# Branch projections taken into the split fp32r stream of a two-layer hybrid decoder

### Which function is being tuned?

```python
BRANCH_W = 512
D_MODEL = 1024
...
    oa = (rmsnorm(oa, prm['gla_norm'][i]) * jax.nn.silu(heads(gg, GLA_H))).reshape(B_, L, -1)
...
    br = jnp.stack([oa, ob, oc, od], axis=2)
    proj = jnp.einsum('blnv,nvd->blnd', br, prm['w_branch'][i])
    gates = jax.nn.sigmoid(mg.reshape(B_, L, N_BRANCH, D_MODEL))
    out = jnp.sum(gates * proj, axis=2) @ prm['w_out'][i]
```

### What was edited?

The projections' tiles join the split stream. At the end of a mixer ScalarE casts the output to fp32r in two halves, and VectorE subtracts to form the remainder, in two halves as well; both lie in memory laid over the mixer's own set of columns that are no longer used. TensorE then runs three fp32r passes per weight block in place of one fp32 matmul, and finishes both output banks of a tile in its last eight passes. `o_final` now counts four per mixer.

```diff
+LOW0 = [[0, 1, 2, 3], [0, 1, 2, 3], [4, 5, 6, 7], [4, 5, 10, 11]]
...
-SPLIT = [t for t, x in enumerate(PLAIN) if x[0] not in ("br", "pproj")]
+SPLIT = [t for t, x in enumerate(PLAIN) if x[0] != "pproj"]
...
+        def o_high(n, k):
+
+            return split_set[n % 2][:, GATE0[n] + k, 0:TOK]
+
+        def o_low(n, k):
+
+            return split_set[n % 2][:, LOW0[n][k], 0:TOK]
...
-                if kind == "br":
-                    pe.wait_ge(o_final, 4 * L + n + 1)
...
                 elif kind == "br":
+                    high, low = split_weights(t)
                     for o in range(2):
                         bank_is_free(t, o)
                         for k in range(4):
-                            src = zblk(n, OUT0[n] + k)[:, 0:TOK]
-                            last = mm(bank(o)[:, 0:TOK], w[4 * o + k], src, start=k == 0, stop=k == 3)
+                            if b == 0 and o == 0:
+                                pe.wait_ge(o_high_ready, 4 * (4 * L + n) + k + 1)
+                            mm(bank(o)[:, 0:TOK], high[4 * o + k], o_high(n, k), start=k == 0, stop=False)
+                            mm(bank(o)[:, 0:TOK], low[4 * o + k], o_high(n, k), start=False, stop=False)
+                    for o in range(2):
+                        for k in range(4):
+                            if b == 0 and o == 0 and k % 2 == 0:
+                                pe.wait_ge(o_low_ready, 4 * (4 * L + n) + k + 2)
+                            last = mm(bank(o)[:, 0:TOK], high[4 * o + k], o_low(n, k), start=False, stop=k == 3)
                         if o == 0:
                             last.then_inc(branch_ps, 1)
...
             def out_norm(L, n, slot):
...
-                for s in range(slot + 1, NSLOT[n]):
+                fill(L, n, slot + 1)
+                for k in range(0, 4, 2):
+                    act.wait_ge(o_final, 4 * m + k + 2)
+                    A(split_set[n % 2][:, GATE0[n] + k:GATE0[n] + k + 2, 0:TOK], zset[n % 2][:, OUT0[n] + k:OUT0[n] + k + 2, 0:TOK],
+                      ACT.Copy).then_inc(o_high_ready, 2)
+                for s in range(slot + 2, NSLOT[n]):
                     fill(L, n, s)
...
                 if n == SSD:
                     for b in range(4):
                         last = stt(o4[:, b, :], o4[:, b, :], PVc("ssd_norm", b), rs4[:, b // 2, :], ALU.mult, ALU.mult)
+                        if b % 2:
+                            last.then_inc(o_final, 2)
                 else:
-                    last = tt(o4, g4, rs4, ALU.mult)
-                last.then_inc(o_final, 1)
-                dve.wait_ge(o_final, m + 1)
+                    for b in range(0, 4, 2):
+                        tt(o4[:, b:b + 2, :], g4[:, b:b + 2, :], rs4[:, b:b + 2, :], ALU.mult).then_inc(o_final, 2)
                 fill(L, n, slot + 1)
+                for k in range(0, 4, 2):
+                    dve.wait_ge(o_high_ready, 4 * m + k + 2)
+                    lows = slice(LOW0[n][k], LOW0[n][k] + 2)
+                    tt(split_set[n % 2][:, lows, 0:TOK], o4[:, k:k + 2, :],
+                       split_set[n % 2][:, GATE0[n] + k:GATE0[n] + k + 2, 0:TOK].bitcast(F32), ALU.subtract).then_inc(o_low_ready, 2)
                 state(L, n)
```

More of the change, by code:

```diff
@@ L319, in build @@
         ffn_low_ready = semaphore("ffn_low_ready")
+        o_high_ready = semaphore("o_high_ready")
+        o_low_ready = semaphore("o_low_ready")
         params_in = [semaphore(f"params{L}_in") for L in range(DEPTH)]
@@ L413, in build @@
         rt_ready = semaphore("rt_ready")
-        abs_small = semaphore("abs_small")
-        abs_gate = semaphore("abs_gate")
+        abs_ready = semaphore("abs_ready")
         act_step = semaphore("act_step")
@@ L472, in build @@
             ffn_high, ffn_low = [flat(x).rearrange("p (f t) -> p f t", f=NF) for x in (ffn_high_t, ffn_low_t)]
+        with (nc.sbuf_tensor("before_branches", [P, (RING + 2 * MIX_SLOTS) * TILE + 3 * KD * TOK + NMIX], F32),
+              nc.sbuf_tensor("branch_split", [P, 24 * ZW], F32R) as branch_split):
+            split_set = [branch_split[:, 12 * ZW * q:12 * ZW * (q + 1)].rearrange("p (b w) -> p b w", w=ZW) for q in range(2)]
         at = [0]
@@ L783, in stream_tile @@
                     pe.wait_ge(stream_act, taken_before(t, "act"))
-                if kind == "br":
-                    pe.wait_ge(o_final, 4 * L + n + 1)
-                w = weights(x) if kind in ("br", "pproj") else None
+                w = weights(x) if kind == "pproj" else None
                 if kind in ("z", "mg", "pgate", "out"):
@@ L1369, in _ @@
                 gla(L)
-                pe.wait_ge(o_final, 4 * L + 1)
+                pe.wait_ge(o_final, 4 * (4 * L + 1))
                 pe.wait_ge(stream_act, taken_before(T_OF[("z", L, 1, 11)] + 1, "act"))
@@ L1374, in _ @@
                 ssd(L)
-                pe.wait_ge(o_final, 4 * L + 4)
                 for b in range(4):
@@ L1440, in prep @@
                 gab = tmp4.rearrange("p k t -> p (k t)")[:, 0:768].rearrange("p (b c) -> p b c", b=3)
-                act.wait_ge(abs_small, L + 1)
+                act.wait_ge(abs_ready, 2 * L + 1)
                 act.wait_ge(small_in[L], 16 * 4)
@@ L1445, in prep @@
                     A(ab[0:r, bs, 0:4], xs[0:r, bs, 0:4], ACT.Tanh, scale=0.5)
-                act.wait_ge(abs_gate, L + 1)
+                act.wait_ge(abs_ready, 2 * L + 2)
                 for r, bs in pads(0):
@@ L1495, in gate @@
                 if 4 * L + n > 0:
-                    act.wait_ge(o_final, 4 * L + n)
+                    act.wait_ge(o_final, 4 * (4 * L + n))
                 A(gate_of(n), zset[n % 2][:, GATE0[n]:GATE0[n] + 4, 0:TOK], ACT.Tanh).then_inc(gate_tanh, 1)
@@ L1825, in prep @@
                     last = stt(ab[0:r, bs, :], xs[0:r, bs, :], -1.0, xs[0:r, bs, :], ALU.mult, ALU.max)
-                last.then_inc(abs_small, 1)
+                last.then_inc(abs_ready, 1)
                 dve.wait_ge(gk_ps, L + 1)
@@ L1834, in prep @@
                     last = stt(gab[0:r, bs, :], gx[0:r, bs, :], -1.0, gx[0:r, bs, :], ALU.mult, ALU.max)
-                last.then_inc(abs_gate, 1)
+                last.then_inc(abs_ready, 1)
                 dve.wait_ge(logs_ready, L + 1)
```

### Where does the old version spend its time?

How to read it: one execution, slowest core, us unless ns; L and a number is a source line. 1 busy time by engine, 2 the same in 40 slices (tenths; PEclk the granted TensorE clock), 3 DMA queues, 4 the chain that set the end, 5 groups by cost and what they waited for, 6 DMA issues and landing times.

```text
span 2673.2 us, 35430 instructions
## 1 busy us (share of the span) xinstructions
PE 2443.0 (91%) x14018; PEld 2121.4 (79%) x14018; DVE 1649.4 (62%) x1916; ACT 1099.6 (41%) x1298; POOL 189.1 (7%) x249
## 2 busy tenths in 40 slices
PE   8899978889999989899978989799999999999986
PEld 7788958876799978798868876778878788787765
DVE  4443564274655464533663364588898988988965
ACT  3331322123244334322222122166676666666643
POOL 0110201021000000211101111000000000000000
PEclk8988979787899999889889688789999999999988
DMA  5323321020345532233321021198899988988942
GB/s 184 103 90 124 133 71 64 32 107 32 133 159 165 167 131 95 90 119 121 113 79 48 24 108 65 55 374 325 305 347 330 336 318 320 343 327 304 349 163 92
DMA packets 163732, 457.44 MB, mean 171 GB/s; under 512 B 9864, under 2 KB 10410, under 8 KB 161010
## 3 DMA queue, kind: packets, MB, share of 16 engines
q1 hardware_dynamic: 159938, 432.23, 45.8%
q0 software_dynamic: 3632, 22.95, 2.3%
HBM read 444.14 MB, written 11.00 MB: 170 GB/s over the span
## 4 chain that ended last, share of the span: by engine, by line
PE 78%; DVE 14%; issue 4%; ACT 2%; DMA 1%; SPq 0%; DVEq 0%; POOL 0%; ACTq 0%; POOLq 0%
PE ps L763 9%; PE ps L764 9%; PE ps L765 9%; PE ps L1292 4%; DVE weights_low L2303 4%; PE ps L1294 4%; PE ps L1293 4%; PE ps L796 4%; PE ps L1313 3%; PE ps L1312 3%; PE ps L1311 3%; PE ps L997 3%; PE ps L912 2%; PE ps L819 1%; PE ps L938 1%
## 5 line engine op out<-in xcount | busy, mean ns | idle before, releaser
L2303 DVE TENSOR_TENSOR weights_low<-expert_raw,weights_high 128x2048 fp32r<-128x2048 f32 x264 | 604.1, 2291 | 74.2 <-PE ps L1313 49.4
L1646 ACT ACTIVATE weights_high<-expert_raw 128x2048 fp32r<-128x2048 f32 x264 | 506.7, 1919 | 259.5 <-PE ps L1294 166.3
L763 PE MATMUL ps<-u_high,mix_high 128*128 128x288 f32 x1800 | 568.6, 316 | 7.2 <-DVE mixer_memory L1787 4.9
L764 PE MATMUL ps<-u_low,mix_high 128*128 128x288 f32 x1800 | 554.5, 308 | 0.0
L765 PE MATMUL ps<-u_high,mix_low 128*128 128x288 f32 x1800 | 551.4, 306 | 0.0
L1766 DVE TENSOR_TENSOR mix_low<-ring,mix_high 128x1024 fp32r<-128x1024 f32 x254 | 315.9, 1248 | 262.3 <-ACT mix_high L1402 261.2
L763 PEld LDWEIGHTS ps<-u_high,mix_high 128*128 128x128 f32 x1800 | 362.0, 201 | 19.4 <-issue 7.1
L764 PEld LDWEIGHTS ps<-u_low,mix_high 128*128 128x128 f32 x1800 | 362.0, 201 | 0.6
L765 PEld LDWEIGHTS ps<-u_high,mix_low 128*128 128x128 f32 x1800 | 361.6, 201 | 0.0
L1402 ACT ACTIVATE mix_high<-ring 128x1024 fp32r<-128x1024 f32 x254 | 267.3, 1053 | 187.1 <-DMA ring<-in_stream 82.6
L1292 PE MATMUL ps<-weights_high,gathered_high 128*128 128x512 f32 x704 | 279.6, 397 | 1.8 <-DVE gathered_low L2315 1.8
(11 more groups left out here) (389 smaller groups left out, 3359.6 us busy)
## 6 DMA issues: line engine op xcount, KB each, us to landing
expert_raw<-in_stream SPq DMA_DIRECT2D x264, 1024.0 KB, 6.0
ring<-in_stream SPq DMA_DIRECT2D x290, 512.0 KB, 3.3
mixer_memory<-in_state POOLq DMA_DIRECT2D x8, 1024.0 KB, 5.3
state_s<-mixer_memory POOLq DMA_DIRECT2D x8, 1024.0 KB, 4.6
mixer_memory<-in_const POOLq DMA_DIRECT2D x2, 1240.0 KB, 6.0
h<-in_x SPq DMA_DIRECT2D x1, 1152.0 KB, 5.1
y<-arena POOLq DMA_DIRECT2D x1, 1152.0 KB, 4.4
state_p<-mixer_memory POOLq DMA_DIRECT2D x8, 128.0 KB, 4.4
```

Source lines behind the costliest of these rows:

```text
L763: mm(out, high[k], u_high[:, k, :], start=k == 0, stop=False)
L764: mm(out, high[k], u_low[:, k, :], start=False, stop=False)
L1646: A(w_high[:, n % HIGHS], raw[n % RAWS], ACT.Copy).then_inc(w_high_ready, 1)
L2303: tt(w_low[:, n % LOWS], raw[n % RAWS], w_high[:, n % HIGHS].bitcast(F32), ALU.subtract).then_inc(w_low_ready, 1)
```

### How fast was the old version?

| profile before | |
|---|---|
| profiled execution | 2675.27 us, span 2673.2 us |
| TensorE (PE) busy | 2443.0 us (91%) |
| VectorE (DVE) busy | 1649.4 us (62%) |
| ScalarE (ACT) busy | 1099.6 us (41%) |
| the chain of work that ended last | PE 78%, DVE 14%, issue 4%, ACT 2% |
| line 796, branch projections on PE | 512 recorded passes, 136.8 us busy |
| line 1766, low parts of stream tiles on DVE | 254 of 1248 ns |
| line 1402, high parts of stream tiles on ACT | 254 of 1053 ns |

### Faster or slower?

The kernel needs nearly the same time, 0.31% more.

The kernel after took 2685.27 us, the median of 20 executions (2670.94 to 2693.79); the kernel before, run beside it, 2675.43 us (2670.84 to 2683.22, 20 executions). The ratio is 1.0031, with a 95% interval of 1.0017 to 1.0046: the change made the kernel slower by 0.3%. In a second series of ten executions the ratio was 1.0027 (1.0011 to 1.0043).

The account below looks back on a forecast made before the run. The token mixers were taken as bound in turns, by TensorE where filler tiles are dense and by VectorE in the convolution stretches. Minus 12 plus 5 made it 7 us faster: 2669 us, range 2654 to 2684.

Parts of the forecast that it names:

- The gain where TensorE sets the pace: Second mixer and after the fourth: shorter projection passes save 24 us of TensorE in all, half of it, 12 us, reaching the end.
- tile subtractions outside the stretches: Half of the weight-tile subtractions, 1.23 us each, fall into ends of mixers or dense stretches, where VectorE idles.
- two subtractions on the path of each convolution stretch: Each convolution stretch takes two tile subtractions on VectorE's path, 2.5 us; 10 us over four stretches.
- half would vanish in waits: Convolution stretches: half of the 10 us vanishes in VectorE's present waits for the projection halves, leaving plus 5 us.
- The other side: ScalarE delays and the 10 us plus about as much again paid in full, ending at 2684 us; slower by over 0.2%: 0.23.
- The tanh on ScalarE: Part of the slower case: ScalarE's casts delay the tanh that the convolution waits for; no separate size given.
- casts of the mixer outputs: Part of the slower case: ScalarE stands at the mixer output before serving the next filler tiles; no separate size given.

### Why was the prediction wrong?

The prediction was 2669 us, faster by 7: 12 us gained where TensorE sets the pace, 5 us paid in the convolution stretches. The kernel took 2685.27 us against 2675.43, slower by 10. A convolution stretch runs from the end of one mixer's state update to the end of the next mixer's convolution (in GDN with the q and k normalisation behind it); there are four, for GDN and SSD in two layers. To split a weight tile is to cast it on ScalarE to fp32r, the high part, to form the remainder on VectorE, the low part, and to run three short passes in place of one fp32 matmul.

**The main cause.** The second and third branches, whose projections are filler work of the convolution stretches, were split too. That put VectorE's low-part subtractions, and the waits that come with the casts, on the path there, and it cost more than the shorter passes saved elsewhere. With only the first and last branches split, the kernel took 2657.03 us, 17 us faster than before; with all four, 2682.95 us in the same series. The four stretches grew from 199.72 to 217.46 us, and were 198.36 with only the outer branches split, while the rest of the span shrank by 15.8 us. When the low parts of the two inner branches' 16 weight tiles were left out, the stretches fell back to 204.42 us, so these are 13 of the 17.7 us; the kernel then took 2666.44 us, against 2670.94 of the kernel before in that series.

**The gain where TensorE sets the pace was about as large as foreseen.** The step was: 0.09 us per matmul, 24 us of TensorE, half of it on the path, in the second mixer and after the fourth. Passes do start 0.13 us apart, and TensorE was busy 19.3 us less. In two traced executions of the changed kernel 11.3 and 8.3 us came off in these two places, of the 12 foreseen, most of it in the second mixer. The whole time outside the stretches shrank by 15.8 and 10.9 us (2680.3 - 217.69 = 2462.6, against 2473.5), but not by the passes alone: with all the added work kept and the fp32 passes put back it was 5.1 us shorter too (2691.4 - 223.04 = 2468.4). With only the first and last branches split 11.1 us came off in the two places, and 5.1 more in the cores of the GDN mixers, where no projection runs, at a clock of 0.85 in place of 0.83: the 17 us are in part the clock's. That tile subtractions outside the stretches would fall into VectorE's idle time agrees with the traces: leaving out the other 16 as well changed the span by 0.1 us, one trace of each.

**The step that failed: two subtractions on the path of each convolution stretch, 10 us over four, of which half would vanish in waits.** In place of 5 us it measured 17.7 us. Three things were off:

- The count. In the trace each GDN stretch holds four more low-part subtractions than before and each SSD stretch three, not two: those for a branch's first two tiles stand among the fillers that close the mixer before, and VectorE works through them before it begins the convolution. Fourteen of 1.22 us are 17.1 us; 13 us show in the stretches' length. They were put down as falling into "ends of mixers" with idle time to spare.
- The waits. The rows for a convolution stretch came from GDN, and there the waits did take up much of the added work: VectorE's idle time fell from 20.9 and 18.1 us to 17.3 and 16.8, and the two stretches grew by 4.0 us together. In the SSD stretches VectorE had idled for only 6.5 and 7.0 us, and there the waits grew, to 9.5 and 10.6 us, and the two stretches by 13.8. VectorE forms the low part of the tile two ahead before it empties the present tile's banks, so TensorE's longest wait for an emptied bank in the first SSD stretch went from 2.0 to 5.3 us (with those low parts left out it was 2.2 at that place), ScalarE's cast waited up to 7.4 us there for the tile whose slot it needs, and VectorE then waited 2.3 us for the passes, where it had waited 1.4. TensorE's time saved at one clock was spent at the other: its busy time in the four stretches stayed at 145 us, while the granted clock in the SSD stretches fell from 0.95 and 0.91 to 0.88 and 0.79.
- The price of the added work by itself was near three times the 5 us: with all the casts and subtractions kept and fp32 passes put back, the kernel took 2690.26 us, 16 us above the kernel before at the same mean clock. The shorter passes gave back 7 us of that.

**The other side was named and priced.** The strongest way to a slower time, that the 10 us and as much again are paid in full, was put at 2684 us; 2685.27 came. Its reasons held in part. The tanh on ScalarE, which the casts delay, was the smaller share: in the first SSD stretch VectorE waited 1.7 and 0.9 us for it, where it had waited 0.5 us before. ScalarE did stand before its casts of the mixer outputs, for 38.0 us in 12 waits over the whole run; what that cost is not shown.

**What is left open.** The medians (+10 us) are further apart than the first profiled executions (+2 us); a second profiled execution of the changed kernel, of 2682.44 us, has a span 7.1 us above the kernel before, with 18.0 us more in the stretches and 10.9 less elsewhere. Executions of the changed kernel run from 2670.94 us at a mean clock of 0.908 to 2693.79 at 0.898, with a median clock of 0.902 where the kernel before has 0.908. In the SSD stretches the lower clock is not the shorter passes' doing: with the fp32 passes put back it was 0.83 in both. It comes with TensorE's longer waits there; why the changed kernel meets the low clock more often elsewhere is not shown, and the executions near 2692 us were not traced. With the 16 inner low parts left out the SSD stretches were still 8.0 us longer than before (VectorE waited there for tanh and for passes) and the GDN stretches 3.3 us shorter; which of the casts, the slots and the passes does this was not taken apart. Two kernels were not tried: one that empties a tile's banks before it forms the next low part, and one that splits the second branch but not the third.

### What carries over to other kernels?

Trading TensorE time for VectorE and ScalarE work pays only where TensorE sets the pace: sort filler work by the stretch it runs in and change it there alone; here the half of the change that lies elsewhere made the kernel 17 us faster. Stretches of one kind need not have the same room: look at VectorE's idle time in each (some 20 us in a GDN stretch, 7 in an SSD stretch). Count an added operation where it stands in its engine's program order, which may be a stretch before the tile that it serves. An operation put ahead of the one that frees a buffer lengthens the wait of whoever needs that buffer, so idle time seen beside it may be no room for it.

### What did the runs show of the hardware?

The same instructions take different times by when they meet the granted clock. In the changed kernel with the low parts of the two inner branches' 16 weight tiles left out, the GDN mixer's core, from the end of the q and k normalisation to the reciprocal of its output norm, is the same work in both layers; its windows, layer by layer (length, then busy us and instructions of PE, PEld, DVE, ACT and POOL, then the granted clock, DMA share and GB/s):

```profile
373.80:533.90 160.10, 145.11 (x976) 135.35 (x977) 62.41 (x92) 34.87 (x58) 24.58 (x24) 0.86 0.13 43
1346.40:1512.40 166.00, 151.38 (x976) 141.64 (x977) 62.42 (x92) 34.73 (x58) 24.22 (x24) 0.82 0.13 42
```

VectorE's and ScalarE's busy times agree to 0.2 us, TensorE's differ by 6.3 us, and the clock is 0.86 against 0.82. With only the first and last branches split the same stretch of the first layer took 157.40 us at 0.87. Taken up to the mixer's state update, with the same 1081 TensorE instructions in every kernel, it took from 177.3 us at 0.85 to 185.2 at 0.80. The Trainium skill, "TensorE: Matmul & The Clock Gate", Part 1, says that "the default state is throttled, and activity releases the throttle", and that the number of matmuls that run slow at a kernel's start varies between runs of one kernel; the traces agree with the first (after 5.27 us without work TensorE's passes start 0.24 us apart, and 0.13 us apart again within the same tile), and show a variation in the middle of a kernel too, of 6 us in one stretch. So a change worth 10 us in a kernel of many short waits must be timed over many executions: the 20 of the changed kernel spread over 23 us, and its one profiled execution lay 8 us below their median.
